# A product-key expert layer: the expert stage goes from gathered rows to two dense passes over the tables

## The chip, the cores and the metric

The kernel runs on one core of a Trainium2 chip. Its metric is the device time of one launch in microseconds (us). All data and all products are 32-bit floats (f32).

## What is computed

One decoder layer on 256 tokens of width 1024: a token mixer (attention beside a causal convolution), then a feed-forward part that picks experts. Only the second part is touched:

```python
q = (hf @ w_q).reshape(T, 8, 2, 128)                  # T = 256 tokens, 8 heads
s = einsum('thcd,hckd->thck', q, sub_keys)            # 128 first keys, 128 second keys
s1, i1 = top_k(s[:, :, 0], 16)
s2, i2 = top_k(s[:, :, 1], 16)
cand = s1[..., :, None] + s2[..., None, :]            # 16 x 16
top_s, pos = top_k(cand, 16)
expert_idx = (i1*128 + i2 at pos)                     # one of 16384 experts
weights = softmax(top_s)
act  = gelu(einsum('cd,ced->ce', hc, u[ec]))          # 128 picked experts per token
coef = act * weights
out  = einsum('ce,ced->cd', coef, v[ec])
```

`u` and `v` are tables of 16384 rows of 1024 floats, 67.1 MB each. A token picks 8 x 16 = 128 experts.

## The kernel before, in words

Every engine has its own program; order is kept by semaphores. SyncE (SP) streams weight tiles of 128 x 1024 floats (512 KB); TensorE (PE) multiplies; ScalarE (ACT) and VectorE (DVE) empty PSUM; GpSimd (POOL) issues some transfers.

The token mixer fills the first 370 us: projections in `column_tile` (L546 to 555, eight products 128x128 by 128x256 for a tile), attention, then for token tile 0 (128 tokens) the output projection `out_part(0, k)` (L767 to 776). From there the order of PE is written out by hand in L827 to 868. `attention_out_half(1, j)` (L714) and `out_part(1, k)` finish the mixer for token tile 1, and in the gaps `h2_transposes` (L778), `query_columns` (L810, the query projection by one 512 KB tile of `w_q`) and `subkey_scores` (L800) begin the expert part for tile 0.

The expert part before: DVE finds the 16 best of both key sets and of their sums (`first_unit`, then `retrieve(k, part)`, L1421, one unit for each head and token tile, 16 units), and writes 16 expert numbers for each token into `idx`. POOL issues 256 indirect transfers (L516): transfer n brings, to each of 128 tokens, one row of `peer_uv`, which holds the u row and the v row of an expert side by side (8 KB a token, 1 MB a transfer), into one of 12, later 16, slots `rowat`. DVE multiplies the u half with the token's own `h2` row and sums (`expert_dots`, L1479). ACT applies gelu (L1068) and makes a diagonal matrix of each coefficient (L1071). PE multiplies the diagonal matrix with the v half in two products of 128x512 (`expert_chunk`, L787 to 797), accumulating into two banks of PSUM for each token tile. `finish_tile(t)` (ACT L1113, DVE L1549) normalises and adds; SP writes the result out (L437).

In the kernel after, the names that the steps below speak of are `keys_pair(q)`, `chosen_weights(g)`, `value_rows(i, t)` on PE, `keys_out(q)`, `weights_out(g)` on ACT, `head(t, h)`, `decode(t)`, `one_hots(g)`, `weights_in(g)`, `keys_in(q)` on DVE, and a loop of `tensor_scalar` on POOL. They stand in the diff.

Of the kernel before, what the change touches and what calls it, by code (L numbers as in the profile page):

```python
# [23 lines left out]
I32 = mybir.dt.int32  # L24
# [5 lines left out]
P = 128  # L30
# [32 lines left out]
CH = 4  # L63
CPT = NE // CH
HU = 1
SEG = HU * TOPK // CH
UNITS = TT * CPT // SEG

# [7 lines left out]
T_GLU, T_MERGE, T_QUAD, T_VC, T_V, T_CO, T_AO, T_OUT, T_WQ, TILES = 0, 16, 32, 53, 55, 63, 71, 79, 87, 103  # L76
# [6 lines left out]
SOON, SLOTS, LATE = 12, 16, 84  # L83
ATTN_FREE = {1: 3, 2: 5, 3: 7, 4: 8}
MERGED_FREE, HALF_FREE, OUT_FREE = 6, 8, 10


STEPS = [(m, (0,)) for m in range(6)]
for _m in (0, 2, 4):
    STEPS += [(_m, (1,)), (_m + 1, (1,)), (_m + 6, (0, 1)), (_m + 7, (0, 1))]  # L90
STEPS += [(m, (0, 1)) for m in range(12, 2 * PH)]
SCORED = [[1 + min(i for i, (mm, ts) in enumerate(STEPS) if mm == m and t in ts) for m in range(2 * PH)]
          for t in range(TT)]
WQ_ORDER = [m for m, ts in STEPS if TT - 1 in ts]
DEEP = 4
LAST = 3
# [7 lines left out]
def row_places():  # L104

    order, place, before, seen = list(range(SOON)), [], [], {}
    for n in range(TT * NE):
        if n == LATE:
            order = list(range(SOON, SLOTS)) + order
        s = order.pop(0)  # L110
        order.append(s)
        place.append(s)
        before.append(seen.get(s, (0, -1)))
        seen[s] = (before[n][0] + 1, n)
    return place, before


PLACE, BEFORE = row_places()


WQ_PLACES = tuple(range(RING + DT, RING + DT + 6))


def tile_places():

    place, turn, prior, last = [], [], [], {}
    for n in range(TILES):
        m = n - T_WQ
        s = n % RING if n < T_OUT else RING + n - T_OUT if m < 0 else WQ_PLACES[m % 6]
        place.append(s)  # L130
        prior.append(last.get(s, -1))
        turn.append(turn[prior[n]] + 1 if s in last else 2 if T_OUT <= n < T_WQ else 1)
        last[s] = n
    return place, turn, prior
# [5 lines left out]
def used(n):  # L140

    return n + 1 if n < T_WQ else T_WQ + 1 + WQ_ORDER.index(n - T_WQ)

# [5 lines left out]


def landed(n):

    return 16 * (BEFORE[n][0] + 1)


def shares_of(c):

    return [(s, s + 1) for s in range(CH)] if c >= TT * CPT - LAST else [(0, CH)]


def shares_done(c):

    return c + (CH - 1) * max(0, c - (TT * CPT - LAST))

# [25 lines left out]
def build(nc, a, out):  # L190
    ctx = ExitStack()
    with ctx:
# [3 lines left out]
        def sem(name):  # L196
# [3 lines left out]
        ring = sb("ring", [P, RING, D])  # L200
        arena = sb("arena", [P, 12, D])
# [8 lines left out]
        hT = sb("hT", [P, DT, SEQ])  # L210
# [5 lines left out]
        subk = kT_[:, D:D + 2 * PH * NK].rearrange("p (m k) -> p m k", k=NK)  # L216
# [3 lines left out]
        y = sb("y", [P, DT, SEQ])  # L220
        yf = y[:, :, :].rearrange("p a b -> p (a b)")
        sig = sb("sig", [P, 2 * DT, SEQ])
# [5 lines left out]
        sc = sb("sc", [P, 4096])  # L228
        scratch = [sc[:, D:2 * D], yf[:, 0:D]]
        sworks = [v[:, 0:256].rearrange("p (m k) -> p m k", k=NK) for v in scratch]  # L230
        cands = [v[:, 256:512].rearrange("p (h c) -> p h c", h=HU) for v in scratch]
        cworks = [v[:, 0:256].rearrange("p (h c) -> p h c", h=HU) for v in scratch]
        onehs = [v[:, 512:512 + 2 * TOPK * TOPK].rearrange("p (u e c) -> p u e c", u=2, c=TOPK) for v in scratch]
        rows = [sc[:, 2 * D:3 * D], sc[:, 3 * D:4 * D], sig[:, 12:16, :].rearrange("p a b -> p (a b)"),
                V[:, :, :].rearrange("p a b -> p (a b)")]
# [17 lines left out]
        squares = [junk, yf[:, 0:D]]  # L253
        PT = arena[:, 4:8, :].rearrange("p a b -> p (a b)").rearrange("p (u k t) -> p u k t", u=2, t=512)
        scaled = [sc[:, 1024:2048], sc[:, 1024:2048]]
# [42 lines left out]
        iota16 = sb("iota16", [P, TOPK])  # L298
# [19 lines left out]
        e12 = sb("e12", [P, 2, TOPK])
        idx = sb("idx", [P, TT * CPT, CH], I32)
# [1349 lines left out]
```

## Time and profile before

| | us |
|---|---|
| median of 3 runs | 1077.52 (1076.81 to 1078.42) |
| span of the profiled execution, first to last instruction | 1074.3 |
| what lies around the span, by the three runs | 2.5 to 4.1, at the median 3.2 |
| PE busy | 954.7 (89%) |
| DVE busy | 732.4 (68%) |
| POOL busy | 337.1 (31%) |
| ACT busy | 297.0 (28%) |
| moved by DMA | 361.91 MB |

The profile gives the span of one execution, not that execution's own device time; the three timed runs stand for it. A slice of the page is a fortieth of the span, 26.9 us. A matmul of f32 appears in the trace as two records of PE, so counts of records are twice the counts of products. PE's busy time is modelled: a matmul's record reaches past the start of the next, so the rate of a dense run is the time of the run over its count, not the mean of one record.

### The profile page before, as it was taken

What the parts mean: (1) busy time and instruction counts of PE and PEld (TensorE: products, weight loads), DVE (VectorE), ACT (ScalarE), POOL (GpSimd) and SP (SyncE); (2) the same over time, 40 slices, a digit from 0 to 9 for tenths busy, and PEclk for the clock granted to TensorE, in tenths of its full rate; (3) what the DMA queues carried; (4) which work ended last, traced back from release to release, by engine and by line L of the source; (5) the groups of instructions that cost most, each with busy time, mean ns of one, the idle gap of its engine ahead of it and who ended that gap; (6) DMA issues with size and microseconds to landing.
All of it is one profiled execution on the core that took longest, in us unless ns stands there. A gap on an engine that the chain in (4) does not pass through costs nothing.

```text
span 1074.3 us, 11042 instructions
## 1 busy us (share of the span) xinstructions
PE 954.7 (89%) x3303; PEld 567.7 (53%) x3303; DVE 732.4 (68%) x1933; ACT 297.0 (28%) x811; POOL 337.1 (31%) x325
## 2 busy tenths in 40 slices
PE   7999999999999999899999878787778777778786
PEld 5788888887644675565565433333333323333332
DVE  6699798734456149768748667767678667667554
ACT  3211122254456121523312312212322212212222
POOL 0101003021000015445435644455444454444430
PEclk9999999999999999999999987999889999999899
DMA  9967748886100809999999999999999999999994
GB/s 364 403 248 224 266 150 333 333 306 132 59 20 6 339 32 409 423 384 423 421 422 422 420 423 421 423 424 421 423 423 422 422 423 423 422 423 423 422 423 172
DMA packets 63290, 361.91 MB, mean 337 GB/s; under 512 B 7500, under 2 KB 8156, under 8 KB 30078
## 3 DMA queue, kind: packets, MB, share of 16 engines
q0 software_dynamic: 43280, 292.59, 67.0%
q1 hardware_dynamic: 19950, 68.61, 17.2%
q8 instruction: 27, 0.44, 0.2%
q14 instruction: 33, 0.27, 0.1%
HBM read 359.58 MB, written 1.59 MB: 336 GB/s over the span
## 4 chain that ended last, share of the span: by engine, by line
PE 49%; DMA 35%; DVE 8%; ACT 2%; POOL 2%; issue 2%; SPq 2%; ACTq 0%; POOLq 0%; DVEq 0%
DMA arena<-in_peer_uv,idx 21%; PE pb L553 18%; PE pb L794 14%; DMA ring<-in_peer_uv,idx 10%; DMA qk<-in_peer_uv,idx 2%; PE pb L709 2%; PE pb L679 2%; PE pb L722 2%; PE pb L732 2%; DVE arena L1479 2%; DMA arena<-in_w_ada 2%; PE pb L587 1%; PE pb L774 1%; POOL arena L516 1%; PE pb L823 1%
## 5 line engine op out<-in xcount | busy, mean ns | idle before, releaser
L794 PE MATMUL pb<-arena,sig 128*128 128x512 f32 x416 | 193.3, 616 | 22.4 <-ACT sig L1071 22.4
L794 PE MATMUL pb<-ring,sig 128*128 128x512 f32 x288 | 140.3, 633 | 29.4 <-ACT sig L1071 29.4
L553 PE MATMUL pb<-hT,ring 128*128 128x256 f32 x752 | 162.8, 379 | 0.5 <-ACT arena L899 0.5
L516 POOL DMA_INDIRECT arena<-in_peer_uv,idx x104 | 123.1, 1183 | 113.2 <-PE pb L794 93.1
L1479 DVE CUSTOM_DVE_ANT_0 arena<-arena,sig 128x1024 f32<-128x1024 f32 x104 | 124.4, 1223 | 44.6 <-DMA arena<-in_peer_uv,idx 44.1
L553 PEld LDWEIGHTS pb<-hT,ring 128*128 128x128 f32 x752 | 142.7, 190 | 21.1 <-ACT arena L899 1.7
L794 PEld LDWEIGHTS pb<-arena,sig 128*128 128x128 f32 x416 | 80.9, 197 | 128.9 <-issue 128.7
L1068 ACT ACTIVATE gl<-dot 128x4 f32<-128x4 f32 (+1 forms) x73 | 14.9, 205 | 413.4 <-DVE dot L1479 397.1
L516 POOL DMA_INDIRECT ring<-in_peer_uv,idx x72 | 88.2, 1225 | 91.8 <-PE pb L794 82.4
L1479 DVE CUSTOM_DVE_ANT_0 ring<-ring,sig 128x1024 f32<-128x1024 f32 x72 | 87.7, 1224 | 40.9 <-DMA ring<-in_peer_uv,idx 40.4
L794 PEld LDWEIGHTS pb<-ring,sig 128*128 128x128 f32 x288 | 56.9, 203 | 105.8 <-issue 105.7
L794 PE MATMUL pb<-qk,sig 128*128 128x512 f32 x160 | 81.5, 648 | 27.4 <-ACT sig L1071 27.3
L1199 DVE SCALAR_TENSOR_TENSOR y<-arena,cols,y x240 | 95.2, 474 | 0.0
L1071 ACT ACTIVATE sig<-ident,cf 128x128 f32<-128x128 f32 x256 | 82.8, 390 | 16.8 <-DVE cf L1483 16.8
L516 POOL DMA_INDIRECT qk<-in_peer_uv,idx x40 | 47.0, 1176 | 117.9 <-PE pb L794 64.7
L463 POOL DMA_DIRECT2D arena<-in_w_ada x32 | 17.1, 541 | 167.5 <-DVE modst L1147 131.3
L1479 DVE CUSTOM_DVE_ANT_0 qk<-qk,sig 128x1024 f32<-128x1024 f32 x40 | 49.4, 1235 | 28.8 <-DMA qk<-in_peer_uv,idx 28.2
L794 PEld LDWEIGHTS pb<-qk,sig 128*128 128x128 f32 x160 | 31.0, 201 | 69.5 <-issue 69.3
L1290 DVE CUSTOM_DVE_ANT_0 pair<-pb,arena 128x128 f32<-128x128 f32 (+1 forms) x64 | 20.3, 355 | 37.2 <-PE pb L679 34.8
L794 PE MATMUL pb<-pair,sig 128*128 128x512 f32 x44 | 26.2, 727 | 20.5 <-ACT sig L1071 20.5
L1147 DVE CUSTOM_DVE_ANT_0 arena<-arena,sc 128x1024 f32<-128x1024 f32 x32 | 37.9, 1223 | 8.9 <-DMA arena<-in_w_ada 8.3
L794 PE MATMUL pb<-hT,sig 128*128 128x512 f32 x72 | 38.3, 658 | 0.4 <-ACT sig L1071 0.4
(313 smaller groups left out, 1263.0 us busy)
## 6 DMA issues: line engine op xcount, KB each, us to landing
ring<-in_w_stream SPq DMA_DIRECT2D x79, 512.0 KB, 7.2
arena<-in_w_ada POOLq DMA_DIRECT2D x32, 512.0 KB, 11.7
arena<-in_w_ada SPq DMA_DIRECT2D x12, 512.0 KB, 11.7
arena<-in_w_stream SPq DMA_DIRECT2D x8, 512.0 KB, 6.6
arena<-in_w1k SPq DMA_DIRECT2D x6, 512.0 KB, 8.6
spare<-in_w_stream SPq DMA_DIRECT2D x6, 512.0 KB, 8.5
pair<-in_w_stream SPq DMA_DIRECT2D x5, 512.0 KB
sig<-in_w_ada SPq DMA_DIRECT2D x4, 512.0 KB, 14.8
```

Of the source, the lines that this page charges most:

```text
L516: nc.gpsimd.indirect_dma_start(out=rowat[PLACE[n]], out_offset=None, in_=a["peer_uv"], in_offset=bass.IndirectOffsetOnAxis(ap=idx[:, c, e: ...
L553: last = mm(pb[:, bank, 0:SEQ], w[:, k * P:(k + 1) * P], src[:, k, :], start=(k == 0), stop=(k == DT - 1))
L679: mm(pb[:, n % 2, 0:2 * keys], qT[0:DQK, h, tt * P:(tt + 1) * P], kT[0:DQK, g, 1:3, 0:keys], start=True, stop=True).then_inc(p_s, 1)
L709: last = mm(o, V[:, kb, (b * GROUPS + g) * DV:(b * GROUPS + g + 1) * DV], PT[:, gi % 2, b * (tt + 1) + kb, :], start=False, stop=((b, kb) ...
L722: last = mm(pb[:, MERGE_BANK[q], side * P:(side + 1) * P], tile_at[SLOT[tile]][:, k * P:(k + 1) * P], hT[:, k, t * P:(t + 1) * P], start=( ...
L732: last = mm(pb[:, 4, 0:SEQ], ring[:, SLOT[T_CO + j], k * P:(k + 1) * P], y[:, k, :], start=(k == 0), stop=(k == DT - 1))
L794: last = mm(pb[:, 4 + 2 * t + hf, :], diag[:, c % DEEP, e, :], rowat[PLACE[n]][:, D + hf * 512:D + (hf + 1) * 512], start=(i == 0 and e == ...
L1071: fn(diag[:, b, s, :], ident[:, :], ACT.Copy, scale=cf[:, b, s:s + 1]).then_inc(a_dg, 1)
L1147: V_.tensor_tensor_reduce(out=w[:, s, :], in0=w[:, s, :], in1=cact, scale=1.0, scalar=0.0, op0=ALU.mult, op1=ALU.add, accum_out=modst[:, s ...
L1199: ins = V_.scalar_tensor_tensor(out=y[:, j, :], in0=upad[:, j, k:k + SEQ], scalar=w, in1=y[:, j, :], op0=ALU.mult, op1=ALU.add)
L1290: V_.tensor_tensor_reduce(out=S[:, n % 4, b, 0:keys], in0=pb[:, n % 2, b * keys:(b + 1) * keys], in1=tb[:, h, SEQ - keys:SEQ], scale=-SCAL ...
L1479: V_.tensor_tensor_reduce(out=u, in0=u, in1=h2[:, c // CPT, :], scale=1.0, scalar=0.0, op0=ALU.mult, op1=ALU.add, accum_out=dot[:, c % DEE ...
```

## The change

The gather goes. Both tables are streamed once, in full, and every token is multiplied with every expert:

- Experts are taken by their second key: tile i of `peer_u` (128 of them, 512 KB each) holds the 128 experts with second key i, and `keys_pair(q)` multiplies two tiles with `h2T` of all 256 tokens (8 products of 128x256 for a tile). Gelu of it is kept for all experts in `G`, 128 KB in each partition: first key in the partition, second key and token in the free dimension.
- The softmax weights are put in the same layout by one-hot products. For token t, `oh[..., 0, ...]` is the one-hot of the first key of its 128 picks (128 picks x 128 keys, made by POOL), `oh[..., 1, ...]` that of the second key times the weight (made by DVE). One product of 128x128 by 128x128 gives the token's 128 x 128 weight matrix; `chosen_weights(g)` does four tokens, 64 groups in all, two groups after each of the pairs 26 to 57. ACT copies the part for keys not yet multiplied into `G`, DVE multiplies the part already there.
- `value_rows(i, t)`: tile i of `peer_v` is multiplied by the slice i of `G`, two products of 128x512 for each of two token tiles, 128 tiles.
- The query projection is done for token tile 0 and then for tile 1, streaming `w_q` twice (32 tiles of 8 products of 128x128), with 32 scores.
- All 16 heads are retrieved before the first one-hot; the picks are transposed after pair 25 (`TURN_AT`).
- `ring`, `arena`, `hT`, `y`, `sig`, `sc` become parts of one tensor `field`, which `G` covers. SP issues all 288 tiles of the stream into 9 places.

```diff
+            for n in range(STREAM):
+                if n >= PLACES:
+                    sp.wait_ge(stream_used, n - PLACES + 1)
+                src = a["w_query"][n % QS] if n < S_U else a["peer_u"][n - S_U] if n < S_V else a["peer_v"][n - S_V]
+                sp.dma_start(place_at[n % PLACES], src).then_inc(place_in[n % PLACES], 16)
...
-            for n in range(TT * NE):
...
-                nc.gpsimd.indirect_dma_start(
-                    out=rowat[PLACE[n]], out_offset=None, in_=a["peer_uv"],
-                    in_offset=bass.IndirectOffsetOnAxis(ap=idx[:, c, e:e + 1], axis=0),
-                ).then_inc(row_in[PLACE[n]], 16)
+            g.wait_ge(a_selT, 2)
+            for gi in range(NG):
+                if gi >= 2:
+                    g.wait_ge(p_w, gi - 1)
+                for j in range(TG):
+                    t = gi * TG + j
+                    nc.gpsimd.tensor_scalar(oh[:, gi % 2, 0, j, :], iota[:, :], selT[:, 0, t:t + 1], None, ALU.is_equal
+                                            ).then_inc(g_oh, 1)
...
+            def keys_pair(q):
+                if q >= 2:
+                    pe.wait_ge(a_ge, gelus(q - 1))
+                for i in (2 * q, 2 * q + 1):
+                    n = S_U + i
+                    pe.wait_ge(place_in[n % PLACES], 16 * (n // PLACES + 1))
+                    for k in range(DT):
+                        last = mm(pb[:, q % 2, (i % 2) * SEQ:(i % 2 + 1) * SEQ], place_at[n % PLACES][:, k * P:(k + 1) * P],
+                                  h2T[:, k, :], start=(k == 0), stop=(k == DT - 1))
+                    last.then_inc(stream_used, 1)
+
+            def chosen_weights(g):
+                pe.wait_ge(g_oh, TG * (g + 1))
+                pe.wait_ge(v_oh, TG * (g + 1))
+                if g >= 4:
+                    pe.wait_ge(v_w, g - 3)
+                for j in range(TG):
+                    last = mm(pb[:, 2 + g % 4, j * NK:(j + 1) * NK], oh[:, g % 2, 0, j, :], oh[:, g % 2, 1, j, :],
+                              start=True, stop=True)
+                last.then_inc(p_w, 1)
+
+            def value_rows(i, t):
+                n = S_V + i
+                if t == 0:
+                    pe.wait_ge(place_in[n % PLACES], 16 * (n // PLACES + 1))
+                for hf in range(2):
+                    last = mm(pb[:, 4 + 2 * t + hf, :], G[:, i, t * P:(t + 1) * P],
+                              place_at[n % PLACES][:, hf * 512:(hf + 1) * 512], start=(i == 0), stop=(i == NK - 1))
+                return last
...
+            pe.wait_ge(a_q, 2 * QS)
+            for q in range(PAIRS):
+                keys_pair(q)
+                if q == TURN_AT:
+                    pe.wait_ge(a_s, 2 * QS)
+                    for c in range(3):
+                        pe.wait_ge(v_sel, c + 1)
+                        for t in range(TT):
+                            last = nc.tensor.transpose(pb[:, 2 + c // 2, (c % 2 * TT + t) * P:(c % 2 * TT + t + 1) * P],
+                                                       sel[:, c, t, :], ident[:, :])
+                        last.then_inc(p_selT, 1)
+                for g in groups_after(q):
+                    if g == 0:
+                        pe.wait_ge(a_selT, 2)
+                    chosen_weights(g)
+            pe.wait_ge(v_w, NG)
+            pe.wait_ge(a_w, NG)
+            for i in range(NK):
+                if i % 2 == 0 and mixed(i // 2 + 1):
+                    pe.wait_ge(v_um, mixed(i // 2 + 1))
+                last = value_rows(i, 0)
+                if i < NK - TAIL:
+                    value_rows(i, 1).then_inc(stream_used, 1)
+            last.then_inc(p_v, 1)
+            for i in range(NK - TAIL, NK):
+                last = value_rows(i, 1)
+            last.then_inc(p_v, 1)
...
+            def keys_out(q):
+                n = tokens_before(q)
+                act.wait_ge(stream_used, S_U + 2 * q + 2)
...
+            def one_hots(g):
+                for j in range(TG):
+                    t = g * TG + j
+                    V_.tensor_scalar(oh[:, g % 2, 1, j, :], iota[:, :], selT[:, 1, t:t + 1], selT[:, 2, t:t + 1],
+                                     ALU.is_equal, ALU.mult).then_inc(v_oh, 1)
+
+            def weights_in(g):
+                k = keys_before(g)
+                dve.wait_ge(a_w, g + 1)
+                dve.wait_ge(a_ge, gelus(k // 2))
+                dst = G[:, 0:k, g * TG:(g + 1) * TG]
+                V_.tensor_tensor(dst, pb[:, 2 + g % 4, :].rearrange("p (j i) -> p i j", j=TG)[:, 0:k, :], dst, ALU.mult
+                                 ).then_inc(v_w, 1)
+
+            def keys_in(q):
+                n = tokens_before(q)
+                dve.wait_ge(a_ge, gelus(q) + 1)
+                dve.wait_ge(a_w, n // TG)
+                dst = G[:, 2 * q:2 * q + 2, 0:n]
+                V_.tensor_tensor(dst, temp[:, q % 2, :, 0:n], dst, ALU.mult).then_inc(v_um, 1)
...
+        "peer_u": f["peer_u"][0].reshape(NK, NK, DT, P).transpose(1, 3, 2, 0).reshape(NK, P, D),
+        "peer_v": f["peer_v"][0].reshape(NK, NK, D).transpose(1, 0, 2),
```

## Rows read from the trace of the kernel before

**Rows 1.** The page: engines, then DMA rate in 40 slices.
```profile
PE 954.7 (89%) x3303; PEld 567.7 (53%) x3303; DVE 732.4 (68%) x1933; ACT 297.0 (28%) x811; POOL 337.1 (31%) x325
GB/s 364 403 248 224 266 150 333 333 306 132 59 20 6 339 32 409 423 384 423 421 422 422 420 423 421 423 424 421 423 423 422 422 423 423 422 423 423 422 423 172
```

**Rows 2.** Stretches: a:b length, PE PEld DVE ACT POOL busy, clock, DMA, GB/s.
```profile
62.00:207.00 145.00, 145.00 (x672) 127.51 (x672) 127.93 (x290) 25.16 (x66) 12.67 (x24) 1.00 0.68 242
...
423.30:1068.20 644.90, 543.57 (x1377) 255.44 (x1375) 448.17 (x1117) 163.48 (x443) 295.12 (x247) 0.94 0.99 414
```

**Rows 3.** The chain that ended last, 600 to 700 us: start, length, what.
```profile
615.35 25.54 DMA qk<-in_peer_uv,idx
...
660.68 30.77 DMA ring<-in_peer_uv,idx
```

**Rows 4.** PE in order of time: start, length, line, count, [idle before, what ended it].
```profile
389.96 1.04 PE L782 MATMUL pb<-ident,sig 128*128 128x128 f32 x8
...
416.43 7.03 PE L774 MATMUL pb<-arena,y 128*128 128x512 f32 x16
423.30 1.88 PE L794 MATMUL pb<-qk,sig 128*128 128x512 f32 x4
...
622.18 3.75 PE L794 MATMUL pb<-ring,sig 128*128 128x512 f32 x4 [2.84 <-ACT sig L1071]
...
643.23 3.75 PE L794 MATMUL pb<-pair,sig 128*128 128x512 f32 x4 [4.00 <-ACT sig L1071]
```

**Rows 5.** SP's queue in order of time, 340 to 480 us.
```profile
365.51 1.19 SPq L419 DMA_DIRECT2D spare<-in_w_stream  x2
```

**Rows 6.** The chain, dense runs of PE: start, length, records.
```profile
62.25 145.25 PE pb L553 x672
...
455.46 1.80 PE pb L823 x16
...
461.56 6.87 PE pb L794 x16
...
479.19 0.45 PE pb L806 x4
```

**Rows 7.** DVE in order of time: one retrieval from first to after last.
```profile
417.38 0.48 DVE L1408 MAX8 v<-sc 128x8 f32<-128x128 f32 x2
...
423.16 0.17 DVE L1440 TENSOR_SCALAR pa<-p 128x16 uint32<-128x16 uint32 x1
```

**Rows 8.** DVE and ACT groups by shape: count, busy us, mean ns, idle before.
```profile
L1479 DVE CUSTOM_DVE_ANT_0 arena<-arena,sig 128x1024 f32<-128x1024 f32 x104 | 124.4, 1223 | 44.6 <-DMA arena<-in_peer_uv,idx 44.1
...
L1303 DVE TENSOR_SCALAR pair<-pair,rz,gates 128x128 f32<-128x128 f32 x32 | 9.6, 344 | 0.6
...
L1218 DVE TENSOR_TENSOR y<-y,pb 128x2048 f32<-128x2048 f32 x1 | 2.3, 2286 | 1.9 <-PE pb L596 1.9
...
L1552 DVE TENSOR_TENSOR sc<-pb,V 128x512 f32<-128x512 f32 x2 | 1.4, 692 | 2.7 <-PE pb L794 2.6
...
L979 ACT ACTIVATE arena<-pb 128x512 f32<-128x512 f32 x16 | 9.2, 576 | 4.6 <-PE pb L692 4.6
```

**Rows 9.** POOL groups by shape, the same columns.
```profile
L516 POOL DMA_INDIRECT arena<-in_peer_uv,idx x104 | 123.1, 1183 | 113.2 <-PE pb L794 93.1 <-issue 10.1 <-PE pb L774 5.8
...
L449 POOL TENSOR_SCALAR_AFFINE_SELECT ident<-ident 128x128 f32<-128x128 f32 x1 | 0.3, 282 | 0.2 <-POOL ident L448 0.2
L447 POOL MEMSET ones<- 128x128 f32 x1 | 0.2, 204 | 0.0
```

**Rows 10.** DMA issues: queue, count, KB each, us to landing.
```profile
ring<-in_w_stream SPq DMA_DIRECT2D x79, 512.0 KB, 7.2
```

**Rows 11.** Stretches around two gaps of PE, columns as in Rows 2.
```profile
600.00:616.00 16.00, 12.77 (x33) 5.76 (x32) 13.20 (x41) 6.21 (x15) 11.78 (x11) 1.00 1.01 422
616.00:642.00 26.00, 20.38 (x40) 8.12 (x38) 16.60 (x34) 2.98 (x11) 14.13 (x13) 0.87 1.01 423
642.00:650.00 8.00, 6.77 (x10) 2.99 (x11) 6.57 (x25) 1.48 (x5) 1.10 (x2) 0.58 1.01 422
```

**Rows 12.** The end of the span, in order of time.
```profile
1066.20 1.96 PE L794 MATMUL pb<-arena,sig 128*128 128x512 f32 x4 [0.51 <-ACT sig L1071]
...
1070.38 1.41 DVE L1560 SCALAR_TENSOR_TENSOR x<-sc,rstd,x 128x512 f32<-128x512 f32 x2
```

More of the change, by code:

```diff
@@ L81, with groups_after, keys_before, tokens_before @@
 T_REV, T_W1 = 28, T_V
[L83 to L96, printed above, removed]
+QS = 2 * PH
+S_U, S_V, STREAM = 2 * QS, 2 * QS + NK, 2 * QS + 2 * NK
+PLACES = 9
+PAIRS = NK // 2
+TG = 4
+NG = SEQ // TG
+FIRST_W, PER = 27, 2
+EXP_AT, TURN_AT = 22, 25
+TAIL = 8
+def groups_after(q):
+    lo = min(max(0, PER * (q + 1 - FIRST_W)), NG)
+    return range(lo, min(max(0, PER * (q + 2 - FIRST_W)), NG))
+def keys_before(g):
+    return 2 * (FIRST_W + g // PER)
+def tokens_before(q):
+    return TG * groups_after(q).start
+def gelus(q):
+    return sum((tokens_before(i) > 0) + (tokens_before(i) < SEQ) for i in range(q))
+def mixed(q):
+    return sum(tokens_before(i) > 0 for i in range(q))
 C_BADA, C_GPM, C_GOM, C_GPF, C_GOF, C_CB, C_LG, C_LB, C_CW = 0, 48, 56, 64, 72, 80, 88, 96, 104
@@ new lines, in weights_out @@
+            def weights_out(g):
+                act.wait_ge(p_w, g + 1)
+                k = keys_before(g)
+                fn(G[:, k:NK, g * TG:(g + 1) * TG],
+                   pb[:, 2 + g % 4, :].rearrange("p (j i) -> p i j", j=TG)[:, k:NK, :], ACT.Copy).then_inc(a_w, 1)
+            out_norm(0)
+            ffn_norm(0)
+            h2_out(0)
+            query_step(0)
+            query_step(1)
+            score_out(1)
+            query_out(2)
+            query_step(3)
+            score_out(3)
@@ new lines, in _ @@
+            out_norm(1)
+            query_out(4)
+            query_step(5)
+            ffn_norm(1)
+            for i in range(6, 10):
+                query_step(i)
+            h2_out(1)
+            for i in range(10, 2 * QS):
+                query_step(i)
+            score_out(2 * QS - 1)
+            fn(turned[:, :], eps[:, :], ACT.Gelu_apprx_tanh).then_inc(a_turn, 1)
+            act.wait_ge(v_m, TT * DT // 2)
+            for q in range(PAIRS):
+                keys_out(q)
+                if q == EXP_AT:
+                    act.wait_ge(v_wsub, 1)
+                    fn(wsel, wsel, ACT.Exp).then_inc(a_wexp, 1)
+                    fn(turned[:, :], eps[:, :], ACT.Gelu_apprx_tanh).then_inc(a_turn, 1)
+                if q == TURN_AT:
+                    act.wait_ge(p_selT, 2)
+                    fn(selT[:, 0:2, :].rearrange("p c t -> p (c t)"), pb[:, 2, :], ACT.Copy).then_inc(a_selT, 1)
+                    act.wait_ge(p_selT, 3)
+                    fn(selT[:, 2, :], pb[:, 3, 0:SEQ], ACT.Copy).then_inc(a_selT, 1)
+                for g in groups_after(q):
+                    weights_out(g)
@@ L1403, in _, with h2_turned @@
[L1403 to L1405 removed]
+                for hf in range(2):
+                    V_.tensor_scalar(h2[:, t, cs[hf]], x[:, t, cs[hf]], rstd[:, 4 + t:5 + t], None, ALU.mult
+                                     ).then_inc(v_h2, 1)
+            def h2_turned(t):
+                dve.wait_ge(p_h2T, 2 * t + 1)
+                for j in range(DT // 2):
+                    V_.tensor_scalar(h2T[:, j, t * P:(t + 1) * P], pb[:, OUT_BANK[t], j * P:(j + 1) * P],
+                                     vec4[:, 1, j:j + 1], vec4[:, 2, j:j + 1], ALU.mult, ALU.add).then_inc(v_h2T, 1)
```

647 lines of the change are left out of this document (205 added, 442 removed).

## The prediction

> **What bounds the kernel now.** I read the page first. PE is busy 89% of the span, yet from the nineteenth slice on, all but the last, the DMA rate stands at 420 to 424 GB/s [rows 1], as high as it goes anywhere in this trace. The table of stretches says the same for the expert stage as a whole: from PE's first expert product at 423.3 us to its last at 1068.2 us the DMA engines are busy 99% at 414 GB/s, while PE is busy 543.6 of 644.9 us at a mean clock of 0.94 [rows 2]. The chain of work that ended last runs there through transfers of 25 to 31 us of the gathered rows [rows 3]. The amount fits: 256 gathers of 1.05 MB are 268 MB, and 268 MB at 423 GB/s are 634 us. So the stage is bound by the gather; PE, DVE and ACT have room. The stage before it is the other way round: from 62 to 207 us PE is busy all of 145 us at clock 1.00 with DMA at 0.68 [rows 2], and products of 128x256 follow each other without a gap.
>
> What decides the change is therefore how long PE needs for the dense work. The price of a product is read from dense runs, not from mean durations. 128x256: 672 records, 42 tiles of 8 products, in 145.25 us, so 3.458 us for a tile. 128x512: 16 records (8 products) in 6.87 us, 0.859 us each. 128x128: 16 records in 1.80 us, 0.225 us each, and the same for the scores, 4 records in 0.45 us [rows 6]. All at clock 1.00, its upper level of 2.4 GHz: the cost goes with the columns, and at 128 columns a little above.
>
> **The change part by part.** Up to 423.3 us PE does what it did: the projection of token tile 0, the transposes at 389.96 us, queries 0 to 3 with their scores, and `out_part(1, ...)` until 423.3 us [rows 4]. The merges on DVE come earlier than before, where they were not late. SP can load the 9 first tiles of the stream when attention has left their places; before, the first two tiles of `w_q` go out at 365.5 us [rows 5], behind the last four of `w_out`. 13 tiles of 0.52 MB at 423 GB/s are 16 us, so they are there by some 385 us. I cost all of this at nothing.
>
> From 423.3 us, on PE:
> - Queries 4 to 31: 28 x 1.80 = 50.4 us; scores 4 to 31: 28 x 0.225 = 6.3 us; eight transposes 0.9 us; the last score waits for a copy on ACT, 0.5 us. Together 58.1 us, to 481.4 us. A tile is used up every 2.0 us, 261 GB/s, under the 423 GB/s that the queue reaches, and a transfer lands in 7.2 us [rows 10] while eight are ahead, 16 us. The norms of tile 1 on ACT and DVE fall beside queries 4 to 9; by their present durations PE loses under 1 us to them.
> - Keys: 128 x 3.458 = 442.7 us.
> - One-hot products: 256 x 0.225 = 57.6 us; six transposes 0.7 us.
> - Values: 512 x 0.859 = 439.7 us.
>
> Together 940.7 us, to 1422.1 us. From the last product to the end of the span it is 6.1 us now (1068.2 to 1074.3 us [rows 12]), and the work behind it is the same; token tile 0 is finished beside the last 16 products. Span 1428.2 us; with the 3.2 us between span and median 1431.4 us. By difference: the stage from 423.3 us took 644.9 us and takes 998.8 us, 353.9 us more.
>
> The gather's 634 us go. What replaces them as transfer is 134 MB of tables and 17 MB of `w_q` in two passes, 151 MB, 357 us at 423 GB/s: a key tile is used every 3.46 us and a value tile every 3.44 us, 152 GB/s. It hides under PE with more than half to spare, so halving the traffic pays nothing once PE binds.
>
> What hides on the other engines, per pair of tiles with its two groups (6.92 + 8 x 0.225 = 8.72 us of PE):
> - DVE: eight one-hots at 0.30 us (32 of this form in 9.6 us [rows 8]), two `weights_in` of 216 to 464 elements at no more than 0.69 us each (512 elements from PSUM), `keys_in` at no more than 0.69 us [rows 8]: 4.5 us.
> - ACT: `keys_out` and two `weights_out`, about 1024 elements in four pieces, under two of the 0.58 us that 512 take [rows 8] and the overhead of four, 2 us.
> - POOL: eight one-hots. The trace has no `tensor_scalar` on POOL. Nearest is a select over 128x128 from SBUF to SBUF, 0.28 us; below it a memset of that size, 0.20 us; the dearest thing POOL does is an indirect transfer, 1.18 us [rows 9]. I take the select, for it reads and writes the same shape: 2.3 us a pair. At 1.18 us it would be 9.4 us, 0.7 us over PE, 23 us in 32 pairs; that end goes into the range. Handing these to POOL gains nothing either: DVE with all sixteen would need 6.9 us.
>
> The wait that the change adds is that of the picks: PE's transposes after pair 25, at 481.4 + 26 x 6.92 = 661 us, wait for all heads, and the table stream, queued behind, would stop with it. One retrieval takes DVE 5.8 us [rows 7]; sixteen are 92 us, the two decodes twelve passes of 2048 elements at 2.29 us [rows 8], 27 us, the norms some 12 us. Begun at 406 us this ends near 550 us, over 100 us early. The softmax exponent waits only for ACT's place after pair 22, about 641 us, 20 us ahead.
>
> One rule speaks against this change. The trace shows POOL and DVE side by side in the gather stage with DVE's 128x1024 products at 1.22 us each [rows 8], but no POOL instruction there reads SBUF data as a one-hot does. By the Trainium skill ("SBUF — State Buffer", "Who interferes with whom") POOL and a DVE instruction in a two-port mode or with two SBUF inputs exclude one another for the whole instruction. No run here shows it yet. What turns would cost in this kernel is worked out from rows in the second rival.
>
> **The rivals.**
> 1. Forecast: PE bound throughout, 1431 us, 1424 to 1446 with small gaps between stages.
> 2. POOL (or POOL and DVE by turns) sets the pace of the pairs with groups. Fully by turns: 4.5 + 2.3 = 6.8 us, still under 8.72. It decides from 4.2 us of POOL a pair, 0.53 us a one-hot, if they never overlap, or from 1.09 us if they do. At 1.18 us: 9.4 a pair overlapped, 1455 us; by turns 13.9, 5.2 x 32 = 166 us more, 1597 us. For it: the form is not in the trace. Against: the select at 0.28 us. By the Trainium skill's page "SBUF — State Buffer" strict turns are what to expect; no number above is from it.
> 3. The clock. It sinks where PE has gaps: 1.00 from 600 to 616 us, then means of 0.87 and 0.58, so in part at its lower level of 1.2 GHz, behind gaps of 2.8 and 4.0 us that the gather leaves [rows 4, 11], and 1.00 over 145 us without a gap [rows 2]. If 941 us of dense work got 0.94 as the stage does now, it would cost 941 x (1/0.94 - 1) = 60 us, 1491 us. The dense stage has no gap, so it is unlikely.
> 4. Faster. It needs an f32 product to cost PE about one record, not two: then the 998.8 us take half, and the time is about 1431 - 499 = 932 us, with every other engine still in time. The limit at which the change breaks even is a dense tile at 3.458 x (1 - 354/882) = 2.07 us. Against it: 42 tiles took 145.25 us in this trace with exactly this product [rows 6].
> 5. The picks come late at pair 25. It needs DVE 110 us slower than now; each us beyond is a us of PE. Price in the forecast: none.
>
> **How the numbers follow.** Chances: forecast 0.80; POOL or POOL with DVE 0.09 (a third of it under 1457 us); clock 0.05; late picks or a stream that falls behind 0.04; faster 0.01; something else in the order, within a few us above the forecast, 0.01. I predict 1431.5 us. The range goes from 1424 us (query stage without any wait, products at their shortest) to 1457 us (POOL at the price of its dearest instruction, overlapped) and leaves out some 0.16. A measurement of this kernel can tell about 0.2% from no change; a result within it would need PE to save 354 us of 941, for which there is no case. Faster by over 0.2% 0.01, within 0.00, slower 0.99.
>
> **What would show it.** In the profile after: PE near 98% busy from 423 us to the end at clock 1.00; DMA near 150 GB/s from about 480 us on; key pairs every 6.92 us, every 8.72 us between about 661 and 950 us; PE's waits for POOL or DVE under 1 us in all; the chain almost all PE. Wrong would be: pairs with groups longer than 8.8 us (then the wait before the one-hot products names POOL or DVE), a clock under 1.00 in the dense stage, or a gap of PE at 661 us.

## The result, and the profile after

| | before | after |
|---|---|---|
| median of 4 runs each | 1077.97 us (1076.81 to 1079.35) | 1428.63 us (1428.06 to 1430.78) |
| profiled execution: span, its own time | see the table ahead | 1426.9 us, 1428.58 us |

The dense form is slower: ratio 1.326, 95% interval 1.324 to 1.328. I had predicted 1431.5 us, in a range of 1424 to 1457 us.

The page of the kernel after: span, engines, slices of PE, of TensorE's granted clock and of the DMA rate.

```profile
span 1426.9 us, 16113 instructions
...
PE 1407.6 (99%) x6029; PEld 1011.1 (71%) x6029; DVE 505.9 (35%) x1545; ACT 216.5 (15%) x604; POOL 181.2 (13%) x323
...
PEclk9999999999999999999999999999999999999999
...
GB/s 375 346 211 232 226 351 265 102 30 76 220 69 258 206 152 157 148 153 142 120 124 126 118 119 119 120 158 150 149 160 147 155 154 149 159 148 153 157 149 43
```

[Rows 1] showed 420 to 424 GB/s from the nineteenth slice to the last but one, and PE with room. Now the rate is 118 to 160 GB/s from the twentieth slice to the last but one, and PE is busy 99% of the span. The bound has changed sides. The table of stretches says the same by stage (columns as in [rows 2]):

```profile
423.00:481.00 58.00, 57.86 (x513) 57.19 (x512) 52.05 (x203) 18.18 (x69) 0.00 (x0) 1.00 0.76 242
481.00:661.00 180.00, 180.00 (x836) 158.46 (x837) 65.70 (x224) 19.95 (x33) 0.00 (x0) 1.00 0.49 154
...
700.00:940.00 240.00, 240.00 (x1330) 217.28 (x1329) 98.76 (x299) 35.19 (x112) 127.87 (x217) 1.00 0.39 122
...
1000.00:1420.00 420.00, 420.00 (x980) 185.99 (x979) 2.98 (x6) 1.67 (x5) 0.00 (x0) 1.00 0.47 145
```

PE has no idle time after 481 us, and the clock is granted at 1.00, its level of 2.4 GHz, in every stretch. In the pairs with groups (700 to 940 us) GpSimd is busy 128 of 240 us and DVE 99, so both wait for PE. The chain of work that ended last (start, length, records) gives the price of each term:

```profile
481.40 179.57 PE pb L774 x832
661.63 6.91 PE pb L774 x32
668.54 1.78 PE pb L784 x16
670.32 6.91 PE pb L774 x32
...
939.81 41.44 PE pb L774 x192
...
981.26 439.48 PE pb L793 x1024
```

The first row is 26 pairs without groups, 52 tiles at 3.453 us; the second and third are a pair with its two groups, 8.69 us, and the fourth opens the next such pair; the last is all 512 value products, 0.858 us each. DVE, GpSimd and ACT do not appear between these rows. The start of the expert stage and the place of the picks, from the timelines of PE and DVE:

```profile
423.67 1.95 PE L751 MATMUL pb<-qk,V 128*128 128x128 f32 x16
...
546.14 2.29 DVE L1383 TENSOR_REDUCE field<-field 128x128 f32<-128x2048 f32 x1
...
642.72 0.42 DVE L1397 TENSOR_REDUCE wsum<-field 128x16 f32<-128x256 f32 x1 [94.29 <-ACT field L1089]
...
643.46 0.43 DVE L1399 TENSOR_TENSOR field<-field,wsum 128x256 f32<-128x256 f32 x1
...
660.81 0.82 PE L834 MATMUL pb<-ident,field 128*128 128x128 f32 x6
661.46 3.62 PE L774 MATMUL pb<-qk 128*128 128x256 f32 x16
```

The last decode ends at 548.4 us, and DVE then stands idle 94 us until ACT has made the exponent. The softmax shares, the last of the three things that PE's transposes wait for, are ready at 643.9 us. At 660.81 us PE turns the picks with no idle time named ahead of it: the wait that the change added is reached 17 us after its last condition was met, and 112 us after the picks were ready. From the first expert product at 423.67 us to the last at 1420.74 us the stage takes 997.1 us against the 644.9 us of [rows 2]: 352.2 us more, which is all but 0.4 us of the difference between the spans (1426.9 - 1074.3 = 352.6 us).

### The profile page after: what moved, and what is told of

It reads as the page before. It is cut to its first block, busy times and chain, and to the rows that moved or that the text cites. A ratio compares the mean times of both kernels' runs of the same rounds, so it can differ in the third digit from the quotient of the medians.

```text
span 1426.9 us, 16113 instructions
## 1 busy us (share of the span) xinstructions
PE 1407.6 (99%) x6029; PEld 1011.1 (71%) x6029; DVE 505.9 (35%) x1545; ACT 216.5 (15%) x604; POOL 181.2 (13%) x323
## 2 busy tenths in 40 slices
DMA packets 65325, 235.36 MB, mean 165 GB/s; under 512 B 7724, under 2 KB 8380, under 8 KB 64862
## 4 chain that ended last, share of the span: by engine, by line
PE 96%; SPq 1%; DMA 1%; DVE 1%; ACT 0%; issue 0%; DVEq 0%; ACTq 0%
PE pb L774 31%; PE pb L793 31%; PE pb L509 12%; PE pb L751 4%; PE pb L784 4%; PE pb L678 2%; PE pb L730 2%; PE pb L665 2%; PE pb L635 2%; PE pb L688 1%; DMA field<-in_w_ada 1%; PE pb L543 1%; PE pb L567 1%; PE pb L648 1%; PE pb L660 1%; PE pb L617 1%
## 5 line engine op out<-in xcount | busy, mean ns | idle before, releaser
L472 POOL TENSOR_SCALAR keys<-iota,qk 128x128 f32<-128x128 f32 x256 | 150.9, 606 | 435.3 <-ACT qk L1095 313.6
L774 PE MATMUL pb<-qk 128*128 128x256 f32 x896 | 197.5, 379 | 0.0
L793 PE MATMUL pb<-qk,field 128*128 128x512 f32 x448 | 194.7, 592 | 0.0
L774 PEld LDWEIGHTS pb<-qk 128*128 128x128 f32 x896 | 169.1, 190 | 22.4
L509 PE MATMUL pb<-field 128*128 128x256 f32 x784 | 170.2, 379 | 0.5 <-ACT field L883 0.5
L509 PEld LDWEIGHTS pb<-field 128*128 128x128 f32 x784 | 148.6, 190 | 21.8 <-ACT field L883 1.7
L774 PE MATMUL pb<-qk,spare 128*128 128x256 f32 x480 | 106.6, 379 | 0.0
L793 PE MATMUL pb<-pair,field 128*128 128x512 f32 x240 | 105.6, 592 | 0.0
L774 PE MATMUL pb<-qk,pair 128*128 128x256 f32 x448 | 99.5, 379 | 0.0
L793 PE MATMUL pb<-spare,field 128*128 128x512 f32 x224 | 98.6, 592 | 0.0
```

The costliest lines, as they stand in the source:

```text
L472: nc.gpsimd.tensor_scalar(oh[:, gi % 2, 0, j, :], iota[:, :], selT[:, 0, t:t + 1], None, ALU.is_equal).then_inc(g_oh, 1)
L509: last = mm(pb[:, bank, 0:SEQ], w[:, k * P:(k + 1) * P], src[:, k, :], start=(k == 0), stop=(k == DT - 1))
L774: last = mm(pb[:, q % 2, (i % 2) * SEQ:(i % 2 + 1) * SEQ], place_at[n % PLACES][:, k * P:(k + 1) * P], h2T[:, k, :], start=(k == 0), stop= ...
L793: last = mm(pb[:, 4 + 2 * t + hf, :], G[:, i, t * P:(t + 1) * P], place_at[n % PLACES][:, hf * 512:(hf + 1) * 512], start=(i == 0), stop=( ...
```

## The experiments

The theory: PE's price of the dense products is all that counts, and GpSimd, DVE and the transfers are covered by it. The rivals: GpSimd (by itself, or by turns with DVE) sets the pace of the pairs with groups; the transfers have a part; the order of work, rather than the price of a product, is what costs. The edits below take these one at a time. Their times:

| kernel | us, median (lowest to highest) | ratio to before, 95% |
|---|---|---|
| after | 1428.63 (1428.06 to 1430.78) | 1.3261 (1.3242 to 1.3281) |
| both one-hots on DVE | 1428.96 (1428.65 to 1430.91) | 1.3261 (1.3240 to 1.3282) |
| GpSimd's one-hots made twice | 1458.24 (1457.85 to 1460.15) | 1.3531 (1.3506 to 1.3556) |
| half of each table tile fetched | 1428.94 (1428.74 to 1429.52) | 1.3255 (1.3236 to 1.3275) |
| half of the dense products | 991.31 (990.34 to 996.54) | 0.9191 (0.9175 to 0.9208) |
| DVE's one-hots only for two groups | 1429.26, one execution | |
| bf16 products | 891.6 (889.73 to 895.28) | 0.8287 (0.8262 to 0.8311) |
| the same, run again | 890.95 (889.81 to 891.77) | 0.8268 (0.8257 to 0.8280) |
| bf16, both one-hots on DVE | 889.15 (888.40 to 893.52) | 0.8270 (0.8246 to 0.8294) |
| bf16, one-hots divided 3 to 1 | 864.87 (863.63 to 866.18) | 0.8028 (0.8017 to 0.8039) |

**Both one-hots on DVE.** GpSimd's loop goes, DVE makes the first key's one-hot ahead of the second's.

```diff
-                    nc.gpsimd.tensor_scalar(oh[:, gi % 2, 0, j, :], iota[:, :], selT[:, 0, t:t + 1], None, ALU.is_equal)
...
 def one_hots(g):
+                    V_.tensor_scalar(oh[:, g % 2, 0, j, :], iota[:, :], selT[:, 0, t:t + 1], None, ALU.is_equal)
                     V_.tensor_scalar(oh[:, g % 2, 1, j, :], iota[:, :], selT[:, 1, t:t + 1], selT[:, 2, t:t + 1], ...)
```

> Both one-hots of every token on VectorE, none on GpSimd; nothing is left out. Theory A (TensorE sets the pace of the pairs with groups, 8.69 us each in the trace after): VectorE needs 16 one-hots x 0.30 us + two weights_in and one keys_in of at most 0.62 us = 6.7 us a pair, still under 8.69, so 1428.6 us within 0.2%: putting the first key's one-hots on GpSimd bought nothing. Theory B (the split was needed, since VectorE's work stands in a row behind the groups' products): the products of a pair wait for VectorE, by 1 to 3 us in each of 32 pairs, 1460 to 1525 us.

1428.96 us: nothing lost. The stretches of that kernel show DVE at 137 of 240 us (4.95 us a pair) where it had 99, and PE still without a gap:

```profile
700.00:940.00 240.00, 240.00 (x1330) 217.27 (x1329) 136.82 (x518) 35.09 (x111) 0.00 (x0) 1.00 0.40 122
```

So GpSimd's share of the one-hots is worth nothing here, and it did not set the pace of the pairs: without it the time is the same.

**GpSimd's one-hots made twice.** Each is made a second time into a place that nobody reads, and PE waits for both.

```diff
+                    nc.gpsimd.tensor_scalar(spoil[gi % 2 * TG + j], iota[:, :], selT[:, 0, t:t + 1], None, ALU.is_equal).then_inc(g_oh, 1)
                     nc.gpsimd.tensor_scalar(oh[:, gi % 2, 0, j, :], iota[:, :], ...).then_inc(g_oh, 1)
...
-                pe.wait_ge(g_oh, TG * (g + 1))
+                pe.wait_ge(g_oh, 2 * TG * (g + 1))
```

> GpSimd makes each of its one-hots twice, the first time into a spare place that nobody reads; the result is the same. A one-hot takes GpSimd 0.59 us in the trace after, so 16 are 9.5 us a pair against 8.69 us of TensorE. Theory A (GpSimd runs beside VectorE and is hidden until it is longer than TensorE): 0.8 us more in each of 31 pairs, 24 us, with some handing over between the engines 1450 to 1470 us. Theory B (GpSimd and VectorE exclude one another): 9.5 + 4.6 us a pair, 5.4 x 31 = 167 us more, 1596 us. Theory C (GpSimd is never on the path): 1428.6 us.

1458.24 us. Stretch 700 to 900 us of this kernel (columns as before), and its groups of the one-hots and of their products (line, form and count, busy us, mean ns, idle before and what ended it):

```profile
700.00:900.00 200.00, 188.96 (x1016) 167.55 (x1015) 76.95 (x231) 27.99 (x85) 200.00 (x339) 1.00 0.36 111
```

```profile
L476 POOL TENSOR_SCALAR keys<-iota,qk 128x128 f32<-128x128 f32 x256 | 158.8, 620 | 0.0
...
L1409 DVE TENSOR_SCALAR keys<-iota,qk 128x128 f32<-128x128 f32 x256 | 77.9, 373 | 18.5 <-ACT qk L1099 18.5
L788 PE MATMUL pb<-keys 128*128 128x128 f32 x512 | 70.8, 281 | 19.6 <-POOL keys L476 19.6
```

GpSimd is busy all 200 us, and PE's idle time ahead of the one-hot products names it. 339 one-hots in 200 us are 0.59 us each, 9.4 us a pair, and PE's 8.69 us plus the growth of the span, (1456.5 - 1426.9) / 32 = 0.92 us, are 9.6 us. So the pair is GpSimd's, with 0.2 us of handover, and DVE's 3.7 us (76.95 of 200 us, in pairs of 9.6 us) lie beside it. By turns the pair would have been 9.4 + 3.7 = 13.1 us, and the span 1568 us by these durations (1597 us by those of the prediction). This says of the rule that I had weighed, the Trainium skill's "SBUF — State Buffer", "Who interferes with whom", that it does not take hold between these two kinds of one-hot: DVE's took 373 ns beside a GpSimd that never rested, and 342 ns in the first experiment, where GpSimd made none. Whether DVE's one-hots ran in a two-port mode no row says. For the rule's other case, a DVE instruction with two SBUF inputs, the trace agrees in part: `keys_in` multiplies two pieces of SBUF, and GpSimd's one-hot beside it is held up. Beside a `keys_in` of 448 elements it took 1.08 us, its neighbours 0.59 to 0.64:

```profile
938.65 0.71 DVE L1425 TENSOR_TENSOR field<-work,field 128x448 f32<-128x448 f32 x1 [5.06 <-ACT work L1058]
...
938.67 1.08 POOL L476 TENSOR_SCALAR keys<-iota,qk 128x128 f32<-128x128 f32 x1
```

**Half of each table tile fetched.** Only the first 512 columns of each tile of `u` and `v` are fetched; the products run over what lies in the other half.

```diff
-                sp.dma_start(place_at[n % PLACES], src).then_inc(place_in[n % PLACES], 16)
+                w = slice(0, D if n < S_U else D // 2)
+                sp.dma_start(place_at[n % PLACES][:, w], src[:, w]).then_inc(place_in[n % PLACES], 16)
```

> Of every tile of both tables only the first half of the columns is fetched (256 KB instead of 512 KB); the products are as many and as large, on what stands in the other half. So the tables' traffic is halved and the output is another. Theory A (transfers are wholly under TensorE): 1428.6 us within 0.2%, with DMA near 75 GB/s in the dense stage. Theory B (tiles are sometimes awaited, or the traffic slows the engines' reads): faster by 0.5% or more, under 1421 us.

1428.94 us, at half the rate (columns as above; 154 and 145 GB/s in the kernel after):

```profile
481.00:661.00 180.00, 179.86 (x834) 158.36 (x835) 65.93 (x224) 20.18 (x34) 0.00 (x0) 1.00 0.25 77
...
1000.00:1420.00 420.00, 420.00 (x980) 185.89 (x979) 2.98 (x6) 1.67 (x5) 0.00 (x0) 1.00 0.23 73
```

The change had cut the kernel's traffic from 361.91 to 235.36 MB. At this price of a product that bought nothing, for halving the table traffic once more changes the time by 0.3 us.

**Half of the dense products.** Four of the eight products of a key tile, and of the value products the second half of columns only for the first tile; transfers, one-hots and all waits stay.

```diff
-                    for k in range(DT):
+                    for k in range(DT // 2):
...
-                for hf in range(2):
-                    last = mm(pb[:, 4 + 2 * t + hf, :], G[...], place_at[...][:, hf * 512:(hf + 1) * 512], ...)
+                if i == 0:
+                    mm(pb[:, 5 + 2 * t, :], G[...], place_at[...][:, 512:D], start=True, stop=True)
+                last = mm(pb[:, 4 + 2 * t, :], G[...], place_at[...][:, 0:512], ...)
```

> Half of the dense products left out: four of the eight products of each key tile, and the second 512 columns of the value rows but for the first tile. Tables, one-hots, weights and all other work stay. The output is another. Theory A (the time is the number of products by their price): 512 products of 256 columns at 0.432 us and 254 of 512 columns at 0.859 us less, 221.3 + 218.2 = 439.5 us, so 989 us, 985 to 1000, below the kernel before; a tile is then used every 1.73 us, 303 GB/s. Theory B (a pair with groups is then paced by GpSimd and VectorE by turns, 4.7 + 4.6 = 9.3 us against 5.3): 125 us more, 1115 us. Theory C (the stream falls behind at 303 GB/s): the dense stage takes 134 MB / the rate that it reaches, over 1000 us in all if that is under 295 GB/s.

991.31 us, under the kernel before. (The profiled execution is the longest, 996.5 us; it reached the keys 5.4 us late, after a mean clock of 0.95 from 300 to 395 us.) Its chain of work (start, length, records):

```profile
486.77 89.80 PE pb L774 x416
578.06 4.75 POOL keys L472 x8
584.01 3.46 PE pb L774 x16
589.25 3.46 PE pb L774 x16
...
769.80 218.89 PE pb L794 x510
```

A pair with groups is 5.24 us, 3.46 + 1.78, and still PE's; GpSimd's 4.7 us show only once, at the first groups. This excludes turns a second time: GpSimd's 4.7 us and DVE's 3.5 us a pair (140.74 and 104.58 us busy in the 156 us from 584 to 740 us) would be 8.2 us one after the other. The dense tile is 1.73 us, under the 2.07 us that I had worked out as break-even, and the time falls on the faster side of before. A straight line between the two kernels (3.45 us a tile and 1428.6 us, 1.73 us and 991.3 us) meets the 1078.0 us of before at 2.07 us. This is the experiment that ties the 352 us to the products.

**GpSimd alone.** DVE's one-hots are made for groups 0 and 1 only and used again for the rest.

```diff
-                pe.wait_ge(v_oh, TG * (g + 1))
+                pe.wait_ge(v_oh, TG * min(g + 1, 2))
...
                     weights_in(g)
-                    if g + 2 < NG:
-                        one_hots(g + 2)
```

> DVE makes its one-hots for groups 0 and 1 alone and these are used again for the later groups (so the weights are wrong from the third group on); GpSimd's one-hots, the products and everything else stay. It asks what sets the 0.59 us that one of GpSimd's one-hots took in the changed kernel (eight in 4.73 us), where the prediction had estimated 0.28 us. Theory A (it is the instruction's own price): still 0.57 to 0.61 us each, eight in 4.6 to 4.9 us. Theory B (it is lengthened by DVE's one-hots, two per pair of groups interleaved with it): it falls towards 0.3 us in the groups that no DVE one-hot accompanies. Both: the time stays within 2 us of the changed kernel's 1428.6 us, because TensorE covers it.

The groups of the one-hots in the kernel after, then GpSimd's group in this kernel, and one of its pairs in order of time:

```profile
L472 POOL TENSOR_SCALAR keys<-iota,qk 128x128 f32<-128x128 f32 x256 | 150.9, 606 | 435.3 <-ACT qk L1095 313.6 <-PE pb L784 121.8
...
L1405 DVE TENSOR_SCALAR keys<-iota,qk 128x128 f32<-128x128 f32 x256 | 76.3, 358 | 18.5 <-ACT qk L1095 18.5
```

```profile
L472 POOL TENSOR_SCALAR keys<-iota,qk 128x128 f32<-128x128 f32 x256 | 149.1, 602 | 437.1 <-ACT qk L1095 313.6 <-PE pb L784 123.5
```

```profile
704.99 4.64 POOL L472 TENSOR_SCALAR keys<-iota,qk 128x128 f32<-128x128 f32 x8 [4.05 <-PE pb L784]
```

Eight in 4.64 us with none of DVE's one-hots beside them: 0.58 us is the instruction's own price. Theory A. Two `weights_in`, which read one input from PSUM, run beside these eight (at 705.35 and 706.24 us) and leave the 0.58 us as it is. `keys_in` does not. In the last nine pairs with groups it has grown enough to meet the first of GpSimd's eight:

```profile
930.66 0.66 DVE L1421 TENSOR_TENSOR field<-work,field 128x480 f32<-128x480 f32 x1 [6.63 <-ACT work L1054]
...
931.01 0.78 POOL L472 TENSOR_SCALAR keys<-iota,qk 128x128 f32<-128x128 f32 x1 [3.91 <-PE pb L784]
```

PE covers that too here. No edit took `keys_in` away, so what it costs is read from these rows alone.

**Products in bf16.** If the price of the product is the only thing wrong, a cheaper product must turn the verdict without touching the order of the work. ACT copies each tile that has landed into one of six bf16 tiles, DVE every second tile of the values; the normalised tokens and the mixed keys are bf16, everything up to the picks and the one-hot products stays f32. This gives up precision in both table products, which the f32 kernels do not. The core of the edit:

```diff
+            def cast(i):
+                cast_ready(act, i)          # tile landed, and the bf16 tile read by PE
+                fn(cast_at[i % CASTS], place_at[(S_U + i) % PLACES], ACT.Copy).then_inc(a_rt, 1)
...
-                        last = mm(pb[...], place_at[n % PLACES][:, k * P:(k + 1) * P], h2T[:, k, :], ...)
+                        last = mm(pb[...], cast_at[i % CASTS][:, k * P:(k + 1) * P], h2Tb[:, k, :], ...)
```

> The dense stage's products in bf16: ACT copies each tile of 128x1024 that has landed into one of six bf16 tiles (DVE copies every second tile of the value stage), the normalised tokens and the mixed keys are bf16 as well, and the last 4 tiles instead of 8 are held back for the second half of tokens; queries, sub-key scores, picks, one-hots and their products stay f32. Theory A (TensorE's price per product is all that makes the dense form slow; 3.46 and 3.44 us a tile against 1.24 us that 512 KB take at the 423 GB/s of the stage before): with a bf16 product at anything below 0.155 us per 256 columns the transfers or the engines beside become the bound. Keys before the groups: 27 pairs by ACT, 2 copies of 1.06 us and one gelu of 0.69 = 2.8 us, to 481 + 5 + 27 x 2.8 = 562; 32 pairs with groups by GpSimd, 8 x 0.59 = 4.73 us, to 713; 5 pairs to 727; 115 tiles still to come by DMA at 1.24 us, to 870; tail 6 us: 880 us (860 to 930), well below the kernel before (1077.9). Theory B (the order of work of the dense form, not the price of the products, costs the time: picks, handovers between ACT, GpSimd, DVE and TensorE at each pair): over 1000 us, with TensorE waiting in the pairs with groups for more than 5 us each.

891.6 us, where 880 was expected: 185 us under the kernel before (1076.72 us on the same chip). Run again:

> The kernel with bf16 products once more, unchanged, on the same chip as the one with the one-hots divided otherwise, so that the two can be compared: 889 to 893 us.

890.95 us. PE in order of time in the second of these runs, then two of its stretches:

```profile
602.70 1.16 PE L803 MATMUL pb<-keys 128*128 128x128 f32 x8 [0.82 <-POOL keys L492]
603.69 1.91 PE L793 MATMUL pb<-field 128*128 128x256 bf16 x16
605.44 1.06 PE L803 MATMUL pb<-keys 128*128 128x128 f32 x8
607.32 1.16 PE L803 MATMUL pb<-keys 128*128 128x128 f32 x8 [0.82 <-POOL keys L492]
```

```profile
600.00:680.00 80.00, 64.33 (x544) 58.01 (x543) 63.39 (x188) 50.01 (x103) 80.00 (x137) 1.00 0.66 226
...
740.00:860.00 120.00, 91.43 (x384) 31.32 (x384) 33.32 (x48) 50.55 (x48) 0.00 (x0) 1.00 1.03 418
```

Two tiles are 16 records in 1.75 us (603.69 to 605.44) where f32 had 32 records in 6.91: half the records, each half as long. Now the covers are gone one by one. The pair takes 4.62 us, which is eight one-hots of GpSimd; it is busy 80 of 80 us and PE waits for it. The value stage runs at 418 GB/s with a DMA share of 1.03, about the rate of the gather in [rows 1], and PE, DVE and ACT have room, so it is bound by transfers. Theory B asked for over 1000 us and waits of 5 us a pair; it is out.

**bf16, both one-hots on DVE.** The edit of the first experiment on the bf16 kernel.

> The kernel with bf16 products, and both one-hots made by DVE. With f32 products this move cost nothing (1428.96 against 1428.63 us), because TensorE took 8.7 us a pair and DVE 7.1. Theory A (GpSimd's share is worth nothing only while TensorE covers it): DVE then needs 16 x 0.30 + 2 x 0.55 + 0.5 = 6.4 to 7 us a pair against 4.73 us on GpSimd: 32 pairs x 1.7 to 2.3 = 54 to 74 us more than the kernel with bf16 products and GpSimd's one-hots. Theory B (the split is worth nothing anywhere, some other step of the pair bounds it): within 10 us of it.

889.15 us, where 54 to 74 us more were expected. My theory A had failed, or it looked so. Stretch 600 to 700 us, the groups of the two one-hots and their products, and three of them in order of time:

```profile
600.00:700.00 100.00, 78.46 (x656) 69.89 (x653) 100.00 (x388) 61.07 (x125) 0.00 (x0) 1.00 0.63 215
```

```profile
L1431 DVE TENSOR_SCALAR keys<-iota,qk 128x128 f32<-128x128 f32 x256 | 85.6, 334 | 0.0
...
L1429 DVE TENSOR_SCALAR keys<-iota,qk 128x128 f32<-128x128 f32 x256 | 70.0, 274 | 5.1 <-ACT qk L1117 5.1
L796 PE MATMUL pb<-keys 128*128 128x128 f32 x512 | 70.8, 281 | 31.9 <-DVE keys L1429 29.0 <-DVE keys L1431 2.8
```

```profile
622.06 0.27 DVE L1429 TENSOR_SCALAR keys<-iota,qk 128x128 f32<-128x128 f32 x1
622.25 0.33 DVE L1431 TENSOR_SCALAR keys<-iota,qk 128x128 f32<-128x128 f32 x1
622.51 0.27 DVE L1429 TENSOR_SCALAR keys<-iota,qk 128x128 f32<-128x128 f32 x1
```

DVE is busy all 100 us. The sum was wrong in its prices: the last three rows show the one-hot with one operation starting every 0.45 us (622.06, 622.51) with one of two operations between, so a token's two take 0.45 us, not 0.60, because an instruction starts before the one ahead of it has ended. 8 x 0.45 and 1.1 us for the mixed pieces are DVE's 4.7 us a pair, instead of 6.4 to 7. The first experiment had already shown this: its stretch has DVE busy 4.95 us a pair with all sixteen one-hots, not the 7.1 us from which I had reckoned. That is close to GpSimd's 4.62 us by accident, and two readings of "no difference" are left: two different engines at the same length, or a handover that neither sets.

**bf16, one-hots divided 3 to 1.** GpSimd makes three of a group's four, DVE the fourth.

```diff
-                for j in range(TG):
+                for j in range(TG - 1):
                     nc.gpsimd.tensor_scalar(oh[:, gi % 2, 0, j, :], iota[:, :], ...)
...
 def one_hots(g):
...
+                V_.tensor_scalar(oh[:, g % 2, 0, TG - 1, :], iota[:, :], selT[:, 0, t:t + 1], None, ALU.is_equal)
```

> The kernel with bf16 products, in which the two one-hots are divided otherwise: GpSimd makes three of each group's four first-key one-hots and DVE the fourth. With all four on GpSimd it needed 4.62 us a pair and was never idle from 600 to 700 us; with all on DVE, DVE needed 4.7 us and was never idle; the two gave 891.6 and 889.15 us. Theory A (the pair is bound by whichever engine makes most of the one-hots, and both rows are that same bound met twice): GpSimd 6 x 0.58 = 3.5 us, DVE 8 x 0.29 + 2 x 0.225 + 1.3 = 4.1 us, TensorE 4.0 us: 4.1 to 4.3 us a pair, 32 x 0.4 = 13 us less than with four, 876 to 882 us. Theory B (handovers between the engines set 4.6 us whoever makes them): 888 to 893 us.

864.87 us against 890.95 us on the same chip, 26 us less; 876 to 882 had been expected. PE in order of time, a stretch, and the groups of the one-hots:

```profile
602.81 1.91 PE L793 MATMUL pb<-field 128*128 128x256 bf16 x16
604.56 2.27 PE L803 MATMUL pb<-keys 128*128 128x128 f32 x16
606.67 1.91 PE L793 MATMUL pb<-field 128*128 128x256 bf16 x16
```

```profile
600.00:680.00 80.00, 74.91 (x638) 68.07 (x636) 79.23 (x257) 58.05 (x121) 77.82 (x121) 1.00 0.78 264
```

```profile
L492 POOL TENSOR_SCALAR keys<-iota,qk 128x128 f32<-128x128 f32 x192 | 122.7, 655 | 210.9 <-ACT qk L1124 205.2 <-PE pb L803 4.5
```

The pair is 3.86 us, and 32 x (4.62 - 3.86) = 24 us. So the equality was two engines at one length, theory A. My 4.1 us a pair had priced DVE's one-hots at 0.29 and 0.225 us; in this trace they start 0.27 and 0.19 us apart. GpSimd's six would take 3.5 us at the 0.58 us of a one-hot by itself; they take 3.86, for its mean here is 655 ns against 602 with DVE's one-hots gone. PE, DVE and GpSimd are now busy 75, 79 and 78 of 80 us: little is left to shift between them. This kernel beats both of the case, by 20% the one before, at the precision of bf16 in the two table products.

## Why the prediction was right

| step, in the order of the prediction | predicted us | measured us |
|---|---|---|
| first expert product | 423.3 | 423.67 |
| queries, scores, transposes | 58.1 | 57.7 (to 481.40) |
| keys, 128 tiles | 442.7 | 442.0 (3.453 each) |
| one-hot products, 256 | 57.6 | 57.0 (1.78 for 8, 32 times) |
| values, 512 products | 439.7 | 439.5 |
| last product | 1422.1 | 1420.74 |
| span | 1428.2 | 1426.9 |
| around the span | 3.2 | 1.7 |

- **The bound moves from the gather to PE.** Right: rate from 420 to 150 GB/s, PE from 543.6 of 644.9 us to no gap. Halving the bytes, 0.3 us; halving the products, 437 us less.
- **The price from dense runs.** Right to 0.2%, because the rows before held the same shapes and type in unbroken runs [rows 6]. The mean duration of such a product would have misled: a 128x256 record has 379 ns in the groups of the kernel after, and 3.453 us for 16 records is 0.216 each, since records overlap.
- **Nothing lost up to 423.3 us.** Right within 0.4 us, although the merges, the stream and the queries' order around it had all moved.
- **The picks and the exponent.** Predicted ready near 550 us for a turn at 661; ready at 548.4, turned at 660.8. The exponent's 20 us of slack were 18.
- **GpSimd's one-hot.** The term that was far off: 0.28 us estimated from a select, 0.58 measured, so 4.6 us a pair instead of 2.3. The error cost nothing, as PE's 8.69 us cover it: here the forecast was right by its margin and not by its price. DVE's 4.5 us a pair were 3.6, under the same cover. Doubling it made it visible and cost the overlapped price.
- **By turns with DVE.** At 0.58 us GpSimd was past the 0.53 us from which I had let turns decide, so the argument against this rival, the select's 0.28 us, was wrong. The time of the kernel after could not have shown it either: DVE needs 3.6 us a pair there (98.76 of 240 us), not 4.5, and 3.6 + 4.6 = 8.2 us would still hide under 8.69. What excludes it are the doubled one-hots and the half of the products.
- **The clock.** 1.00 throughout; in the bf16 kernels, where PE has gaps again, stretches between 481 and 600 us were granted 0.92 to 1.00, and later ones, with gaps as well, 0.99 or 1.00.
- **Faster.** The break-even of 2.07 us a tile held: 1.73 us gave 991 us, and the line between the two kernels crosses the time before at 2.07 us.
- **Around the span.** The 3.2 us were the median of three executions less the span of another one. With its own span each execution on record differs by 1.7 to 1.8 us, in the kernel before (1076.45 and 1074.7 us, for one) as in the one after, so the span of 1074.3 us was that of an execution near 1076.0 us, faster than all three. This term was mis-sized by 1.5 us.

The remaining 2.9 us of error are 1.7 us in the products and scores, 1.5 us around the span, less 0.4 us lost ahead and 0.1 us of tail.

## What to carry to other kernels

Before trading gathered rows for dense passes, price the dense passes on the matrix engine, from unbroken runs of the same shape and type, and compare with the transfer that they replace: here a 512 KB tile was 3.45 us of f32 products against 1.24 us of transfer at 423 GB/s, and no overlap can hide that. The type of the product decided this trade, not the order of the work, for in bf16 the same plan took 17 to 20% less time than the f32 gather. Whether the gather would gain from bf16 products was not tried; its stage was bound by the transfer of f32 rows. A helper engine's share is worth nothing while another engine covers it; once that cover is gone, try the divisions between "all here" and "all there", since both ends can cost the same and the middle less. And price a loop by the spacing of its instructions in a run, not by the mean duration of one.

## What the runs showed of the hardware

- A compare of 128x128 f32 against a scalar of each partition takes GpSimd 0.58 us from start to start; on DVE one such compare and one with a second operation together take 0.45 us. The select of [rows 9] (0.28 us), of the same size, was no guide to it.
- GpSimd and DVE make these side by side, not by turns. GpSimd's mean was 602 ns with DVE's one-hots gone, 606 ns with them, 620 ns when it never rested, and 655 ns in the kernel in which DVE is busy 79 of 80 us. DVE's mean was 342 ns without GpSimd's one-hots, 358 ns with them and 373 ns beside a GpSimd that never rested.
- A DVE product of two pieces of SBUF does hold GpSimd's one-hot up: beside `keys_in` of 480 elements it took 0.78 us, and 1.08 us beside one of 448 elements that started just before it. A DVE product with one input in PSUM left it at 0.58 us.
- A bf16 product of 128x256 takes 0.109 us, an f32 one 0.432 us.
